# Applying the MLP's norm factor, squared, at the eviction of the down tiles, and moving 16 weight conversions

## The chip, the cores and the metric

The kernel runs as one program on the eight cores of one Trainium2 chip. Each core takes half the tokens (4096) of one of the four sequences and computes the whole layer for them. Cores that work on the second half of a sequence have real context in front of their tokens, the others zeros; the instruction lists are the same. Time is the time of the slowest of the eight cores, in microseconds (us). The engines of a core are TensorE (PE: matmuls; PEld: its weight loads), VectorE (DVE), ScalarE (ACT), GpSimd (POOL) and SyncE (SP); the last two mainly issue DMAs here, SP on a hardware queue (q1), POOL on a software queue (q0).

## What is computed

The reference, cut to what matters for the change:

```
a = rms_norm(x, mix_norm_g)
proj = a @ w_in                       # u_pool, q, k, v
mixed = concat(pool mixer(u_pool), dilated attention mixer(q, k, v))
h = x + mixed @ w_out
c = rms_norm(h, mlp_norm_g)           # h * rsqrt(mean(h*h) + 1e-6) * g
ff = jnp.square(jax.nn.relu(c @ w_up))
h = h + ff @ w_down
```

The norm factor of a token is one positive number r. Since relu(r z) = r relu(z), the square of it is r² relu(z)², so r² may stand behind the down projection instead of r in front of the up-projection.

## The kernel before, in words

A planner in Python (the class Plan and the functions in front of build) writes one list of steps, and each engine's function in build walks this list and emits its part of every step. So the order of the list is the order of each engine's own queue; semaphores join the engines, and an engine works its queue strictly in order.

There are three overlapping stages. **Projection** (up to about 360 us): twelve blocks of 512 tokens are normed and projected. **Attention** (about 361 to 1289 us): 32 head steps of 12 score units, 384 units in all, counted by an index that goes up in twos. For each pair of units PE computes two score banks (L888), ScalarE takes exp (L1117), VectorE multiplies with a bias table (L1313), and PE multiplies with the values one pair later (L975, L981, L985). **MLP and output projection**: eight blocks B of 512 tokens. A block has 8 "o" tiles (step CO, PE L999: mixed @ w_out, one 128-row slice of h each), 32 "u" tiles (CU, L1019: up-projection) and 32 "d" tiles (CD, L1035: down projection, four to an output slice). A tile is 8 matmuls of 512 columns against one 256 KB weight tile. The weight tiles come through a ring of NW = 12 buffers: SP may issue the load of tile w (step LW, L1560) when tile w-12 is done.

The MLP's tiles are fillers of the attention stage: the list mlp_items gives their order, and make_plan sets them to unit indices; what is left after unit 386 follows without attention. The items of block 0 are 8 o tiles from index 102, then item "a" (step CA) and item "n" (step CN), then from index 122 the u tiles. In later blocks the o tiles of block B+1, and its a and n, stand among the d tiles of block B.

The norm of a block: VectorE adds the residual to each o tile (L1342), ScalarE squares the result (L1140), VectorE sums the squares (L1160, L1164, at the end L1168 in step CA). In CN, PE multiplies the sum with ones (L1009), ScalarE takes Ln and Exp (L1145, L1147), and VectorE makes the eight slices of cT, the input of the up-projection, as h times gain times norm factor (L1352). Each matmul of a u tile waits for its slice of cT. ScalarE takes relu of a u tile (L1152), VectorE squares it (L1361), and at the last of four d tiles VectorE adds the bank to h (L1366), which SP stores.

The MLP's weights come as float32 and are converted to bfloat16 in DRAM by 144 DMAs on POOL's queue (step CONV: 16 rows, 256 KB read, 128 KB written each). Of them 104 stand in the projection stage; the last 40, parts of w_down, stand at indices 120 to 164, about 1.7 to each index. POOL issues one when PE has done the score units that stand ahead of it in the list. SP's queue also carries, in list order, the loads of attention values and queries (vsc, qsc, ksc), of the residual of the next block (step XR, L1546, 2 MB), of the next block's mixed input (step LM, L1540, 1 MB), and the stores of attention results (L1527).

## Time and profile before

| | before |
|---|---|
| median of 3 runs | 1732.51 us |
| the three runs | 1623.74, 1732.51, 1814.67 us |
| the profiled execution, its own time | 1625.12 us |
| its span (slowest core, core 0) | 1623.4 us |
| spans of cores 0 to 7 | 1623.4, 1593.5, 1598.2, 1620.6, 1592.5, 1618.9, 1602.2, 1620.6 us |
| core 0 busy: PE, DVE, ACT, POOL | 1529.9 (94%), 818.8 (50%), 699.3 (43%), 206.2 (13%) us |

A busy time is the sum of an engine's instructions in the trace. PE's granted clock is given as a share of full speed: 1.00 is 2.4 GHz, 0.50 is 1.2 GHz. The DMA share is the mean busy share of the core's 16 DMA engines. "Idle before <- X" means that the engine stood still and X was the last thing it waited for.

### The profile page before, as it was taken

The numbers are of one execution on the slowest core, as the hardware profiler recorded it, in microseconds if no ns is written. First come the engines' busy times: TensorE is split into PE (matmuls) and PEld (weight loads), VectorE is DVE, ScalarE is ACT, GpSimd is POOL, SyncE is SP. The second block draws the span as 40 slices with busy tenths as digits, with TensorE's granted clock in tenths as the row PEclk, the third lists the DMA queues.
The fourth block names the chain that finished last, engine by engine and source line by source line (L and its number), as shares of the span: only waits on it lengthen the run. The fifth ranks groups of instructions, "written<-read, shape, count | busy, mean of one in ns | idle before, by whom it ended". The sixth has DMA issues, their size and how long they took to land.

```text
span 1623.4 us, 32965 instructions; the slowest of 8 cores (1592.5 to 1623.4 us)
## 1 busy us (share of the span) xinstructions
PE 1529.9 (94%) x10586; PEld 829.3 (51%) x10768; DVE 818.8 (50%) x1331; ACT 699.3 (43%) x1198; POOL 206.2 (13%) x272
## 2 busy tenths in 40 slices
PE   5999999998778979999999999999999999999999
PEld 2444444447754546555555555555555544444444
DVE  3378777677765435454454445454534533333321
ACT  1867967667844423453244335334422420220220
POOL 1336665550001110000000000000000000000000
PEclk9999999998989989999999999999999999999999
DMA  8989989966839998776684767668666565755553
GB/s 174 193 157 146 164 145 144 196 146 177 279 83 211 223 218 244 221 221 204 177 291 138 217 187 232 186 207 264 178 195 179 187 195 178 250 159 175 174 167 112
DMA packets 175810, 308.06 MB, mean 190 GB/s; under 512 B 40288, under 2 KB 74208, under 8 KB 172064
## 3 DMA queue, kind: packets, MB, share of 16 engines
q1 hardware_dynamic: 165328, 274.03, 57.3%
q0 software_dynamic: 9024, 31.62, 14.4%
q8 instruction: 94, 1.54, 0.4%
q14 instruction: 68, 0.56, 0.1%
q10 hardware_dynamic: 1296, 0.31, 0.1%
HBM read 297.09 MB, written 59.27 MB: 220 GB/s over the span
## 4 chain that ended last, share of the span: by engine, by line
PE 83%; DMA 6%; issue 3%; ACT 2%; SPq 2%; DVE 2%; POOL 0%; DVEq 0%; ACTq 0%; POOLq 0%
PE ps L1035 26%; PE ps L1019 25%; PE ps L926 13%; PE ps L888 6%; PE ps L999 6%; PE ps L981 2%; DMA arena<-wup_bf 2%; PE ps L975 2%; PE ps L985 2%; DMA arena<-xT 2%; DMA ksc<-arena 2%; DMA arena<-wo_bf 1%; PE ps L932 1%; PE ps L899 1%; ACT arena L1117 1%
## 5 line engine op out<-in xcount | busy, mean ns | idle before, releaser
L1019 PE MATMUL ps<-arena 128*128 128x512 bf16 x1980 | 458.1, 381 | 9.6 <-DMA arena<-wup_bf 6.9
L1035 PE MATMUL ps<-arena 128*128 128x512 bf16 x1994 | 460.9, 379 | 3.8 <-DMA arena<-wdn_bf 1.2
L1019 PEld LDWEIGHTS ps<-arena 128*128 128x128 bf16 x2048 | 197.9, 98 | 223.6 <-issue 11.6
L1035 PEld LDWEIGHTS ps<-arena 128*128 128x128 bf16 x2048 | 198.0, 98 | 222.5 <-issue 4.0
L1117 ACT ACTIVATE arena<-ps 128x512 bf16<-128x512 f32 x384 | 210.2, 600 | 227.7 <-PE ps L888 215.8
L926 PE MATMUL ps<-arena 128*128 128x512 bf16 (+1 forms) x1254 | 285.4, 376 | 6.0 <-DVE arena L1188 4.8
L1361 DVE TENSOR_TENSOR arena<-arena 128x512 bf16<-128x512 f32 x256 | 177.0, 693 | 211.4 <-ACT arena L1152 210.7
L1313 DVE TENSOR_TENSOR arena<-arena 128x512 bf16<-128x512 bf16 x384 | 161.6, 429 | 224.4 <-ACT arena L1117 200.1
L1152 ACT ACTIVATE arena<-ps 128x512 f32<-128x512 f32 x256 | 152.8, 597 | 269.9 <-PE ps L1019 259.2
L888 PE MATMUL ps<-arena 128*128 128x128 bf16 (+1 forms) x2048 | 232.8, 216 | 14.2 <-issue 3.6
L926 PEld LDWEIGHTS ps<-arena 128*128 128x128 bf16 x1280 | 123.3, 98 | 150.7 <-issue 8.7
L888 PEld LDWEIGHTS ps<-arena 128*128 128x128 bf16 x2048 | 181.1, 130 | 9.5 <-issue 8.8
L999 PE MATMUL ps<-arena 128*128 128x512 bf16 x484 | 123.4, 386 | 11.9 <-DMA arena<-wo_bf 10.0
L1140 ACT ACTIVATE arena<-arena 128x512 f32<-128x512 f32 x64 | 40.3, 630 | 183.1 <-DVE arena L1342 159.1
L1366 DVE TENSOR_TENSOR arena<-ps,arena 128x512 f32<-128x512 f32 x64 | 44.2, 690 | 113.7 <-PE ps L1035 109.8
L1342 DVE TENSOR_TENSOR arena<-ps,arena 128x512 f32<-128x512 f32 x64 | 44.1, 689 | 94.2 <-PE ps L999 94.0
L999 PEld LDWEIGHTS ps<-arena 128*128 128x128 bf16 x512 | 50.0, 99 | 67.6 <-issue 18.3
L1240 DVE TENSOR_TENSOR arena<-ps,arena 128x512 f32<-128x512 f32 x80 | 66.7, 837 | 22.2 <-PE ps L926 20.8
L1407 POOL TENSOR_TENSOR arena<-arena 128x512 bf16<-128x512 f32 x48 | 65.9, 1376 | 73.3 <-ACT arena L1089 67.8
L1081 ACT ACTIVATE arena<-arena 128x512 bf16<-128x512 f32 x80 | 49.5, 620 | 39.9 <-DVE arena L1240 39.6
L1087 ACT ACTIVATE arena<-ps,small 128x512 f32<-128x512 f32 x80 | 54.4, 680 | 25.9 <-PE ps L932 24.4
L1436 POOL DMA_DIRECT2D wdn_bf<-w_down x64 | 31.6, 496 | 247.6 <-PE ps L888 212.9
(74 smaller groups left out, 1035.8 us busy)
## 6 DMA issues: line engine op xcount, KB each, us to landing
arena<-wup_bf SPq DMA_DIRECT2D x256, 256.0 KB, 3.8
arena<-wdn_bf SPq DMA_DIRECT2D x256, 256.0 KB, 3.1
arena<-vsc SPq DMA_DIRECT2D x64, 384.0 KB, 6.0
arena<-xT SPq DMA_DIRECT2D x8, 2048.0 KB, 9.2
arena<-wo_bf SPq DMA_DIRECT2D x64, 256.0 KB, 3.3
out<-arena SPq DMA_DIRECT2D x64, 256.0 KB, 2.2
arena<-vsc SPq DMA_DIRECT2D x80, 192.0 KB, 4.9
arena<-xT POOLq DMA_DIRECT2D x22, 512.0 KB, 10.3
```

Of the source, the lines that this page charges most:

```text
L888: return e.matmul(o, lhsT=kcols(k["a"], k["j"], p, r, n, wh), rhs=qcols(qr[v_buffer(k["H"] // 2)][k["hh"]], p, r, n), start=True, stop=True)
L926: t = e.matmul(o, lhsT=lhsT, rhs=rhs, start=kt == 0, stop=kt == 7)
L999: t = e.matmul(bank(k["bank"]), lhsT=wring[k["wt"] % NW][:, j, :], rhs=mixb[:, j, :], start=j == 0, stop=j == 7)
L1019: t = e.matmul(bank(k["bank"]), lhsT=wring[k["wt"] % NW][:, j, :], rhs=cT[:, j, :], start=j == 0, stop=j == 7)
L1035: t = e.matmul(bank(k["bank"]), lhsT=wring[k["wt"] % NW][:, j, :], rhs=ffT[:, 8 * q + j, :], start=q + j == 0, stop=q == 3 and j == 7)
L1087: e.activation(out=rsqk[z % 2], in_=bank(k["bank"]), func=AF.Ln, scale=1.0 / 64, bias=eps_t).then_inc(S["mb%d" % k["bank"]], 1)
L1117: e.activation(out=PTr[i % 4], in_=bank(b), func=AF.Exp).then_inc(S["mb%d" % b], 1)
L1152: e.activation(out=rl[k["u"] % 2], in_=bank(k["bank"]), func=AF.Relu).then_inc(S["mb%d" % k["bank"]], 1)
L1240: e.tensor_tensor(out=o, in0=x, in1=y, op=ALU.mult).then_inc(S["mb%d" % bk], 1)
L1313: e.tensor_tensor(out=o, in0=x, in1=y, op=ALU.mult).then_inc(S["p_mul"], 1)
L1361: e.tensor_tensor(out=ffT[:, k["f"], :], in0=r, in1=r, op=ALU.mult).then_inc(S["ff"], 1)
L1407: e.tensor_tensor(out=o.rearrange("p (a r) -> p r a", r=4), in0=r4(raw[z % 4]), in1=r4(rsqk[z % 2]), op=ALU.mult).then_inc(S["z_mul_k"], 1)
```

## The change

1. VectorE no longer makes cT in step CN. Instead ScalarE writes each slice of cT in step CO, as a copy of h scaled with the gain (function Copy, float32 to bfloat16), in front of its squaring. PE's u tiles wait only for these copies.
2. ScalarE's second step in CN takes exp(-ln(...)), which is r², into one of two buffers (rstc).
3. At the last of four d tiles VectorE first multiplies the bank with r² into one of the two relu buffers, then adds that to h. It was one addition. ScalarE's relu of the first two u tiles of a block waits for the last addition of the block before.
4. In block 0, "a" and "n" stand behind u tiles 3 and 7. The u tiles of block 0 begin at index 112, not 122; the spread up to index 198 ends where it did.
5. Sixteen of the 40 late conversions stand at indices 100 to 114, two at each; the other 24 at 116 to 158.
6. The squares have one buffer instead of two. POOL issues the small load hvt after the first loads of x, and poolwv three blocks of x later.

The diff, cut to its core (a line "..." marks what is left out):

```
 def mlp_items():
-    items = [("o", 0, m, 0) for m in range(8)] + [("a", 0, 0, 0), ("n", 0, 0, 0)]
+    items = [("o", 0, m, 0) for m in range(8)]
     for B in range(8):
-        items += [("u", B, f, 0) for f in range(32)]
+        for f in range(32):
+            items.append(("u", B, f, 0))
+            if B == 0 and f in (3, 7):
+                items.append(("an"[f // 7], 0, 0, 0))
...
-    for (x, y), (lo, hi) in zip(zip(cuts, cuts[1:]), ((122, 198), (199, 294), (295, 386))):
+    for (x, y), (lo, hi) in zip(zip(cuts, cuts[1:]), ((112, 198), (199, 294), (295, 386))):
         fill += spread(items[x:y], lo, hi)
-    conv_at = {}
-    left = 144 - P.n["conv"]
+    conv_at = {idx: 2 for idx in range(100, 116, 2)}
+    left = 144 - P.n["conv"] - 16
     for k in range(left):
-        idx = 120 + 2 * (k * 23 // left)
+        idx = 116 + 2 * (k * 22 // left)
         conv_at[idx] = conv_at.get(idx, 0) + 1
...
             elif kind == "CO":
                 ew.wait_ge(S["mb%d" % k["bank"]], k["use"] + 1)
                 B, m = k["B"], k["m"]
-                if m == 1 and B:
+                h = hT[B % 2][:, m, :]
+                if k["ct_free"]:
+                    ew.wait_ge(S["wc"], k["ct_free"])
+                e.activation(out=cT[:, m, :], in_=h, func=AF.Copy, scale=gmlp[:, m:m + 1]).then_inc(S["c_nm"], 1)
+                if m < 2 and B:
                     ew.wait_ge(S["c_ac"], B)
-                elif m > 1 or B:
-                    ew.wait_ge(S["c_add"], 6 * B + (0 if m == 0 else max(1, m - 2)))
-                e.activation(out=sqc[k["m"] % 2], in_=hT[k["B"] % 2][:, k["m"], :], func=AF.Square).then_inc(S["c_sq"], 1)
+                elif m >= 2:
+                    ew.wait_ge(S["c_add"], 6 * B + m - 1)
+                e.activation(out=sqc if m else acc, in_=h, func=AF.Square).then_inc(S["c_sq"], 1)
             elif kind == "CN":
...
-                e.activation(out=rstc, in_=rstc, func=AF.Exp, scale=-0.5).then_inc(S["c_rs"], 1)
+                e.activation(out=rstc[B % 2], in_=rstc[B % 2], func=AF.Exp, scale=-1.0).then_inc(S["c_rs"], 1)
             elif kind == "CU":
...
+                if k["B"] and k["f"] < 2:
+                    ew.wait_ge(S["d_h"], 8 * k["B"])
                 e.activation(out=rl[k["u"] % 2], in_=bank(k["bank"]), func=AF.Relu).then_inc(S["mb%d" % k["bank"]], 1)
...
-            elif kind == "CN":
-                ew.wait_ge(S["c_rs"], k["B"] + 1)
-                if k["ct_free"]:
-                    ew.wait_ge(S["wc"], k["ct_free"])
-                for m in range(8):
-                    e.scalar_tensor_tensor(out=cT[:, m, :], in0=hT[k["B"] % 2][:, m, :], scalar=gmlp[:, m:m + 1], in1=rstc,
-                                           op0=ALU.mult, op1=ALU.mult).then_inc(S["c_nm"], 1)
...
             elif kind == "CD":
                 if k["q"] == 3:
-                    h = hT[k["B"] % 2][:, k["m"], :]
+                    B, m = k["B"], k["m"]
+                    h, scaled = hT[B % 2][:, m, :], rl[m % 2]
                     ew.wait_ge(S["wc"], k["wt"] + 1)
-                    e.tensor_tensor(out=h, in0=bank(k["bank"]), in1=h, op=ALU.add).then_inc(S["mb%d" % k["bank"]], 1)
+                    ew.wait_ge(S["c_rs"], B + 1)
+                    e.tensor_tensor(out=scaled, in0=bank(k["bank"]), in1=rstc[B % 2], op=ALU.mult).then_inc(S["mb%d" % k["bank"]], 1)
+                    ew.wait_ge(S["mb%d" % k["bank"]], k["use"] + 1)
+                    e.tensor_tensor(out=h, in0=scaled, in1=h, op=ALU.add).then_inc(S["d_h"], 1)
```

**PE's queue at the norm of block 0.** L999 (L1003 in the changed kernel) is an o tile, L1009 (L1013) the norm's matmul, L1019 (L1023) a u tile, L888 (L892) scores, L975, L981 and L985 (L979, L985 and L989) the products with the values. Before:

```order
L999 MATMUL ps<-arena 128x512 x16
L985 MATMUL ps<-arena 128x128 x8
L888 MATMUL ps<-arena 128x128 x8
L1009 MATMUL ps<-arena,onesm 128x512
L981 MATMUL ps<-arena 128x2x32 x16
L888 MATMUL ps<-arena 128x64 x16
```

Changed, from the same last two o tiles on:

```order
L1003 MATMUL ps<-arena 128x512 x16
L989 MATMUL ps<-arena 128x128 x8
L892 MATMUL ps<-arena 128x128 x8
L985 MATMUL ps<-arena 128x2x32 x16
L892 MATMUL ps<-arena 128x64 x16
L1023 MATMUL ps<-arena 128x512 x24
L989 MATMUL ps<-arena 128x128 x8
```

Before, the first u tile stands 13 rows behind the norm's matmul; now three u tiles stand 5 rows behind the last o tile, and the norm's matmul comes only after the eighth u tile.

**SP's queue around the residual load of block 1.** L1546 (L1551) loads the residual, L1560 (L1565) weight tiles, L1503, L1520 and L1522 (L1508, L1525, L1527) attention values, L1484 (L1489) keys, L1540 (L1545) the mixed input. Before:

```order
L1503 DMA arena<-vsc 128x1536 x4
L1492 DMA arena<-qsc 64x1024
L1520 DMA arena<-vsc 128x4x192
L1522 DMA arena<-vsc 128x768
L1520 DMA arena<-vsc 128x192
L1522 DMA arena<-vsc 128x768
L1484 DMA arena<-ksc 128x2048
L1527 DMA mixs<-arena 128x512
L1560 DMA arena<-wup_bf 128x1024 x4
L1546 DMA arena<-xT 128x4096
L1560 DMA arena<-wup_bf 128x1024
```

Changed:

```order
L1551 DMA arena<-xT 128x4096
L1565 DMA arena<-wup_bf 128x1024 x2
L1508 DMA arena<-vsc 128x1536 x4
L1565 DMA arena<-wup_bf 128x1024 x2
L1545 DMA arena<-mixs 128x8x512
L1565 DMA arena<-wup_bf 128x1024 x2
L1497 DMA arena<-qsc 64x1024
L1525 DMA arena<-vsc 128x4x192
L1527 DMA arena<-vsc 128x768
L1525 DMA arena<-vsc 128x192
L1527 DMA arena<-vsc 128x768
L1489 DMA arena<-ksc 128x2048
```

Before, the residual stood behind the values, the keys and four weight tiles; now it stands ahead of the values and keys, with six weight tiles between.

## Rows read from the trace of the kernel before

**Rows 1.** Spans and mean granted clock of two cores

```profile
core 0: 1623.4 us, clock 0.982
core 1: 1593.5 us, clock 0.988
```

**Rows 2.** Windows of core 0: from:to length, busy (count) by engine, clock, DMA share, GB/s

```profile
440.00:467.60 27.60, 22.54 (x233) 14.51 (x237) 16.53 (x30) 12.67 (x24) 0.00 (x0) 0.94 0.34 100
467.60:487.30 19.70, 10.50 (x155) 9.85 (x155) 13.58 (x27) 10.90 (x20) 0.91 (x2) 0.74 0.31 80
487.30:520.60 33.30, 32.79 (x266) 19.28 (x270) 20.26 (x34) 18.65 (x35) 5.91 (x13) 1.00 0.98 213
520.60:532.00 11.40, 4.78 (x12) 1.78 (x13) 1.72 (x5) 1.20 (x3) 0.00 (x0) 0.71 0.80 193
585.50:601.00 15.50, 5.52 (x35) 3.25 (x36) 1.39 (x3) 1.40 (x3) 0.00 (x0) 0.67 0.96 249
440.00:620.00 180.00, 146.62 (x1292) 91.64 (x1315) 87.25 (x154) 74.34 (x133) 18.37 (x38) 0.91 0.77 181
```

**Rows 3.** Waits of PE, core 0, 440 to 640 us: total, times, longest

```profile
PE ps L999 <- DMA arena<-wo_bf: 10.0, 1, 10.0
PE ps L1019 <- DMA arena<-wup_bf: 6.9, 1, 6.9
PE ps L981 <- DVE arena L1168: 5.2, 1, 5.2
PE ps L975 <- DVE arena L1313: 3.7, 1, 3.7
...
PE ps L1035 <- DMA arena<-wdn_bf: 1.2, 1, 1.2
```

**Rows 4.** Chain of waits, one piece: start, length, what

```profile
498.50 28.47 DMA arena<-wup_bf
```

**Rows 5.** DMA issues, whole span: count, KB each, median us to landing

```profile
arena<-wup_bf SPq DMA_DIRECT2D x256, 256.0 KB, 3.8
...
arena<-xT SPq DMA_DIRECT2D x8, 2048.0 KB, 9.2
```

**Rows 6.** DMA issues, 487 to 500 us

```profile
arena<-xT SPq DMA_DIRECT2D x1, 2048.0 KB, 27.6
```

**Rows 7.** DMA, 490 to 600 us: POOL's queue (packets, MB, share of 16 engines), its issues

```profile
q0 software_dynamic: 1024, 4.20, 26.2%
...
wdn_bf<-w_down POOLq DMA_DIRECT2D x28, 128.0 KB, 8.7
```

**Rows 8.** Waits of PE, core 1, 440 to 640 us

```profile
PE ps L1009 <- DVE arena L1168: 4.7, 1, 4.7
...
PE ps L1019 <- DMA arena<-wup_bf: 2.4, 1, 2.4
```

**Rows 9.** Groups of instructions: count, busy us, mean ns, idle before

```profile
L1019 PE MATMUL ps<-arena 128*128 128x512 bf16 x1980 | 458.1, 381 | 9.6 <-DMA arena<-wup_bf 6.9
...
L1117 ACT ACTIVATE arena<-ps 128x512 bf16<-128x512 f32 x384 | 210.2, 600 | 227.7 <-PE ps L888 215.8
...
L1240 DVE TENSOR_TENSOR arena<-ps,arena 128x512 f32<-128x512 f32 x80 | 66.7, 837 | 22.2 <-PE ps L926 20.8
...
L1081 ACT ACTIVATE arena<-arena 128x512 bf16<-128x512 f32 x80 | 49.5, 620 | 39.9 <-DVE arena L1240 39.6
```

**Rows 10.** Instructions by line: count, shortest/median/longest ns, first and last start us

```profile
L1352 DVE SCALAR_TENSOR_TENSOR arena<-arena,small x64: 722/747/753, 475.1 to 1497.0; 128x512 bf16<-128x512 f32 x64
L1093 ACT ACTIVATE arena<-ps,small x32: 662/670/688, 119.1 to 363.4; 128x512 bf16<-128x512 f32 x32
```

**Rows 11.** Waits of PE, core 0, 620 to 1624 us

```profile
PE ps L888 <- ACT arena L1117: 1.0, 5, 0.2
```

**Rows 12.** Timeline, core 0: start, length, engine, line, operation, count, idle before

```profile
1.56 0.68 POOL L1370 DMA_DIRECT2D hvb<-c_hv  x1 [0.86 <-POOLq L664]
...
497.80 0.55 SPq L1546 DMA_DIRECT2D arena<-xT  x1
...
1620.35 0.69 DVE L1366 TENSOR_TENSOR arena<-ps,arena 128x512 f32<-128x512 f32 x1 [6.21 <-PE ps L1035]
```

More of the change, by code:

```diff
@@ L548, in mlp_item @@
         P.bump("c_rs")
-        P.bump("c_nm", 8)
-        P.add("CN", B=B, bank=bank, use=use, ct_free=TILE_AT[("u", B - 1, 31, 0)] + 1 if B else 0)
+        P.add("CN", B=B, bank=bank, use=use)
         return
@@ L556, in mlp_item @@
         P.bump("c_sq")
+        P.bump("c_nm")
         assert P.total["y_mul"] >= 7
-        P.add("CO", B=B, m=m, wt=w, bank=bank, use=use)
+        P.add("CO", B=B, m=m, wt=w, bank=bank, use=use, ct_free=TILE_AT[("u", B - 1, 31, 0)] + 1 if B else 0)
     elif what == "u":
@@ L575, in mlp_item @@
             P.banks.append(bank)
+            P.bump("d_h")
             P.bump("st%d" % ((B % 2) * 8 + m), 16)
@@ L792, in build @@
     rl = [C.take(2048, F32) for _ in range(2)]
-    rstc = C.take(2048, F32)
-    sqc = [C.take(2048, F32) for _ in range(2)]
+    rstc = [C.take(2048, F32) for _ in range(2)]
+    sqc = C.take(2048, F32)
     acc = C.take(2048, F32)
@@ L1135, in act @@
                 B, m = k["B"], k["m"]
-                if m == 1 and B:
+                h = hT[B % 2][:, m, :]
[3 more added lines that the diff above has]
+                if m < 2 and B:
                     ew.wait_ge(S["c_ac"], B)
-                elif m > 1 or B:
-                    ew.wait_ge(S["c_add"], 6 * B + (0 if m == 0 else max(1, m - 2)))
-                e.activation(out=sqc[k["m"] % 2], in_=hT[k["B"] % 2][:, k["m"], :], func=AF.Square).then_inc(S["c_sq"], 1)
+                elif m >= 2:
+                    ew.wait_ge(S["c_add"], 6 * B + m - 1)
+                e.activation(out=sqc if m else acc, in_=h, func=AF.Square).then_inc(S["c_sq"], 1)
             elif kind == "CN":
-                ew.wait_ge(S["c_on"], k["B"] + 1)
-                if k["B"]:
-                    ew.wait_ge(S["c_nm"], 8 * k["B"])
-                e.activation(out=rstc, in_=bank(k["bank"]), func=AF.Ln, scale=1.0 / D, bias=eps_t).then_inc(S["mb%d" % k["bank"]], 1)
+                B = k["B"]
+                ew.wait_ge(S["c_on"], B + 1)
+                if B >= 2:
+                    ew.wait_ge(S["d_h"], 8 * (B - 1))
+                e.activation(out=rstc[B % 2], in_=bank(k["bank"]), func=AF.Ln, scale=1.0 / D, bias=eps_t).then_inc(S["mb%d" % k["bank"]], 1)
                 ew.wait_ge(S["mb%d" % k["bank"]], k["use"] + 1)
-                e.activation(out=rstc, in_=rstc, func=AF.Exp, scale=-0.5).then_inc(S["c_rs"], 1)
+                e.activation(out=rstc[B % 2], in_=rstc[B % 2], func=AF.Exp, scale=-1.0).then_inc(S["c_rs"], 1)
             elif kind == "CU":
@@ L1156, in add_square @@
         ew.wait_ge(S["c_sq"], 8 * B + m + 1)
-        if m == 1:
-            if B:
-                ew.wait_ge(S["c_ac"], B)
-            e.tensor_tensor(out=acc, in0=sqc[0], in1=sqc[1], op=ALU.add).then_inc(S["c_add"], 1)
-            return
-        ew.wait_ge(S["c_add"], 6 * B + m - 1)
+        if m > 1:
+            ew.wait_ge(S["c_add"], 6 * B + m - 1)
         if m < 7:
-            e.tensor_tensor(out=acc, in0=acc, in1=sqc[m % 2], op=ALU.add).then_inc(S["c_add"], 1)
+            e.tensor_tensor(out=acc, in0=acc, in1=sqc, op=ALU.add).then_inc(S["c_add"], 1)
             return
@@ L1167, in add_square @@
             ew.wait_ge(S["c_on"], B)
-        e.tensor_tensor(out=accb, in0=acc, in1=sqc[1], op=ALU.add).then_inc(S["c_ac"], 1)
+        e.tensor_tensor(out=accb, in0=acc, in1=sqc, op=ALU.add).then_inc(S["c_ac"], 1)
     def dve(e):
@@ L1378, in pool @@
                                     in_=xT[0, :, 1024 * s:1024 * s + 1024]).then_inc(S["xp%d" % s], 16)
+                    e.dma_start(out=hvt, in_=c_hv).then_inc(S["hvc"], 16)
                     continue
+                if b == 3:
+                    e.dma_start(out=poolwv, in_=pool_w.rearrange("g c d -> c g d")).then_inc(S["ld_pool"], 16)
                 if b == 1:
-                    e.dma_start(out=poolwv, in_=pool_w.rearrange("g c d -> c g d")).then_inc(S["ld_pool"], 16)
                     ew.wait_ge(S["wl_v0"], 16)
@@ L1563, in sp @@
                     B, m = k["B"], k["m"]
-                    ew.wait_ge(S["mb%d" % k["bank"]], k["use"] + 1)
+                    ew.wait_ge(S["d_h"], 8 * B + m + 1)
                     e.dma_start(out=out[B, m], in_=hT[B % 2][:, m, :]).then_inc(S["st%d" % ((B % 2) * 8 + m)], 16)
```

1 line of the change is left out of this document (removed).

## The prediction

> **What bounds the kernel now.** I read the spans of the cores first, then busy time by window, then what PE waited for, then the DMA issues of the stretch that stood out.
>
> PE is busy for 94% of the span. From 620 us to the end it waits for almost nothing: the only group of waits over half a microsecond is 1.0 us [rows 11]. So nothing that the change does to ScalarE or VectorE in blocks 1 to 7 can bring time; it can only cost some. What can be won lies where PE stands: between 440 and 620 us, 146.6 of 180 us busy at a mean clock of 0.91 [rows 2]. Three holes matter there, on the slowest core:
>
> - 467.6 to 487.3 us, the norm of block 0. PE waits 5.2 us for VectorE's last sum of squares (L1168) and 3.7 us for a bias multiplication (L1313) [rows 3], which stands in VectorE's queue behind the eight instructions that make cT, the first of them at 475.1 us, 0.747 us each [rows 10]. PE is busy 10.5 us at clock 0.74 [rows 2].
> - 520.6 to 532.0 us: 6.9 us for an up-projection weight tile [rows 3], whose load took 28.5 us from its issue at 498.5 us [rows 4]; the median is 3.8 us [rows 5]. The clock is 0.71, with 4.8 us busy [rows 2].
> - 574 and 585.5 to 601.0 us: 1.2 and 10.0 us for weight tiles [rows 3], in the second one 5.5 us busy at clock 0.67 [rows 2].
>
> After each stand the granted clock is nearer its lower level (1.2 GHz) than 2.4 GHz, so a hole costs more than its idle time. In the DMA share the two kinds of hole differ: 0.31 in the first, but 0.98 ahead of the second and 0.96 in the third [rows 2]. The first is a chain of dependences with DMA engines at rest, the others are a full DMA system.
>
> **What each part is worth**, against the profiled execution's own time, 1625.1 us. That stands 0.1% above the fastest of the three runs shown and 6.2% below their median of 1732.5 us; the forecast is for executions like the profiled one.
>
> *The norm chain of block 0 leaves PE's path.* Instead of waiting for sum, matmul, Ln, Exp and cT, PE finds score units and then u tiles, whose inputs are ScalarE's copies, done one by one behind the o tiles. The norm's matmul comes after the eighth u tile, its factor is wanted only at the first down eviction. Idle time gone: 5.2 + 3.7 = 8.9 us. Clock: 10.5 us of work at 0.74 would be 7.8 at 1.00, so 2.7 us. Together 11.6 us. That the u tiles begin ten indices earlier fills this hole; it adds no PE work, as the number of tiles is the same.
>
> *Sixteen conversions go to indices 100 to 114.* In 490 to 600 us 28 of them took 26.2% of all DMA time on POOL's queue [rows 7], so 0.262 x 110 / 28 = 1.03 us of the whole DMA system each, 16.5 us for sixteen. Their new place is about 443 to 487 us, where the share is 0.34 and 0.31 [rows 2], so 18.2 + 13.6 = 31.8 us of DMA time lie free: they fit, with half left. The stretch behind has 16.5 us less to move.
>
> *Order on SP's queue.* The tile that stood 28.5 us was issued directly behind the 2 MB residual, which took 27.6 us [rows 6] and 9.2 us in the median of the eight [rows 5]; ahead of both stood values, keys and four tiles. In the changed order the residual goes out with little ahead of it, and values, mixed input and keys follow spread over six tiles. The tile behind the residual should then land in some 10 to 15 us (9.2 for the residual, 3.8 for itself), while the ring of twelve gives it over 20.
>
> What is at stake in these two is idle 6.9 + 1.2 + 10.0 = 18.1 us, and clock (1 - 0.71) x 4.8 = 1.4 and (1 - 0.67) x 5.5 = 1.8, so 21.3 us. How much stays? Upper end: all of it. Lower end: none. Core 1 runs the same list and has 2.4 us of DMA waits [rows 8], where it gets over the stretch without the other stand: its span is 30 us shorter [rows 1]. But the slow core will have 139 us of DMA (0.77 x 180) and some 147 us of PE work [rows 2] to fit into what was 180, so both are nearly full, and a queue so full leaves some waits. I take 6 us, nearer to core 1 than to the whole. Gain: 15.3 us.
>
> *Rows of work that change engine.* VectorE loses 64 x 0.747 = 47.8 us [rows 10] and gains 64 multiplications of a bank with r². The trace has two prices for a product or sum that reads a bank: 0.69 us, as the down addition itself [rows 12], and 0.84 us, L1240 with its mixed access patterns [rows 9]; the form here is the first's, so 64 x 0.69 = 44.2 us. The bank is given back after that one instruction, as before. ScalarE gains 64 copies, between 0.62 us (L1081, from SBUF) [rows 9] and 0.67 us (L1093, the same function with a scale, from a bank) [rows 10]; from SBUF, so 0.62, 39.7 us. All are costed at nothing for PE: VectorE stays at half its time, ScalarE goes from 43 to 45%, and of the 227.7 us for which ScalarE stood before its exps, 215.8 were waits for PE [rows 9], so the exps follow PE and not PE the exps. If this cover were gone the price is that of the slower rival below. The second wait that is added, relu of the first two u tiles for the last down addition, has a whole u tile of PE in front of it: 458.1 us for 1980 matmuls are 1.85 us for eight [rows 9], against 0.69 + 0.68 of VectorE.
>
> *Ends.* The last eviction is two instructions in series: plus 0.68 us at the very end, behind an instruction that nothing hides [rows 12]. At the start the first x loads no longer wait for hvt's issue, 0.68 us [rows 12], and PE's first wait is for x. These two cancel; each is bounded by nothing and about 1 us.
>
> Sum: 11.6 + 15.3 = 26.9 us. 1625.1 - 26.9 = 1598.2 us.
>
> **A rule weighed against this.** The residual was issued at 497.8 us [rows 12] and landed after 27.6 us [rows 6], at 525.4; the late tile, next on the same queue, landed at 498.5 + 28.5 = 527.0 [rows 4], 1.6 us behind. The Trainium skill, page "DMA: Bandwidth & Descriptors", section "Queues, rings and completion order", says that on each DMA engine the descriptors of a hardware queue are taken in ring order, and that an engine takes turns between the queues that have work. The trace agrees with the first half. By that rule conversions on POOL's queue never stand in front of a weight tile, they only take turns with it, and what delays it is what SP itself has queued ahead; moving them would bring less than I count. Whether that holds is rival B.
>
> **Rivals.**
>
> *B. The DMA stands stay.* What makes tiles late is SP's own traffic (residual, values, keys), all of which is still there, on one queue and in order. For: the landing of the tile right behind the residual. Against: a quarter of the DMA time in the stretch is conversions, and a queue that takes turns with another is slowed by it. Then only the chain goes: 1625.1 - 11.6 = 1613.5 us.
>
> *C. The chain's gain is eaten too.* PE, no longer held at 467 us, asks for tiles sooner while DMA is full, and waits longer later: the holes move and add up to what they were. For: share 0.98 ahead of the second hole. Against: 31.8 us of free DMA time ahead. Some 1622 us.
>
> *D. Everything goes.* No DMA wait stays, 11.6 + 21.3 us, and up to 3 us more come from the start and from work in the first hole that was slower than its mean clock tells: 1589 to 1592 us.
>
> *E. Slower: ScalarE's queue holds back the exps.* The copy stands in front of the square between the exps of two units, and with a single square buffer the square also waits for VectorE's sum. In the 56 o tiles or so that run beside attention this delays the next exps by 0.62 us each, 35 us, and by 0.68 more where VectorE is late, 73 us in all. It decides if PE's lead over the exps is under that delay. With the gain above: 1633 to 1671 us. For: PE's only waits after 620 us are for exps. Against: they are 1.0 us in total [rows 11].
>
> **How the numbers follow.** Forecast (for 2 to 14 us of DMA stands left, 1594 to 1606 us, with D's extra down to 1591) 0.58; B 0.14; C 0.09; D 0.12; E 0.07. The likeliest gives 1598 us. The range 1588 to 1620 us takes in the forecast, D and B, 0.84. A measurement of this kernel tells about 2% from no change: under 1592.6 us is faster, over 1657.6 us slower. D, and 0.14 of the forecast's cases (few us left, with the extra), give 0.26 for faster. Of E only the upper part is over 2%: 0.04 for slower. Within: 0.70.
>
> **What would show it.** Right: no wait of PE for L1168's successor between 465 and 490 us; clock near 1.00 from 470 us on; share of DMA 0.6 or more between 443 and 487 us; waits for wup_bf, wo_bf and wdn_bf together under 10 us on every core; the cores' spans closer together than now, as the fast ones have only the chain to win. B would show as DMA waits of 15 us and more with landings above 20 us behind the residual; C the same with more; E as waits of L892 for the exps or of the value products for the bias multiplication, hundreds of them, from 600 us on. I am wrong on the cover if PE's idle time from 620 us to the end exceeds today's by more than 3 us.

## The result, and the profile after

The changed kernel takes 1609.12 us in the median of its runs (1608.04 to 1611.23); the kernel before, beside it on the same chip, has undisturbed runs at 1623.74 and 1624.43. The ratio is 0.990, with a 95% interval of 0.989 to 0.992: some 15 us, or 1.0%, within 2% and clearly not zero. The forecast was 26.9 us, 1.65%. The time lies in the range, but a good two fifths of the gain did not come. (Some runs took up to 1884.71 us, with some of their cores at a lower granted clock; every median and ratio here leaves them out.)

The profiled execution took 1611.23 us. Two of its cores, the fastest and the slowest, against [rows 1]:

```profile
core 1: 1587.5 us, clock 0.990
...
core 3: 1609.5 us, clock 0.987
```

The eight spans lay between 1592.5 and 1623.4 us and now lie between 1587.5 and 1609.5. At the slow end 14 us went, at the fast end 5: most of the gain is something that only slow cores had to lose.

What PE waited for on core 3 from 430 to 640 us, after (total, times, longest; answers to [rows 3]):

```profile
PE ps L892 <- ACT arena L1121: 6.9, 7, 4.7
PE ps L985 <- DMA arena<-vsc: 5.3, 1, 5.3
...
PE ps L1023 <- DMA arena<-wup_bf: 2.1, 1, 2.1
...
PE ps L1003 <- DVE arena L1349: 1.5, 2, 1.0
PE ps L1039 <- DVE arena L1349: 1.3, 1, 1.3
```

The waits for the sum and for the bias multiplication are gone (5.2 and 3.7 us), and of 18.1 us for weight tiles 2.1 are left. Two waits are new. One is 5.3 us for attention's values (vsc), a DMA. The other is on every core: the scores (L892) wait for the exps (L1121), 4.7 us in one stand (a *stand* is a stretch in which PE stands still), where before no such wait was longer than 0.8 us. It is the surprise of this case. On core 1, which waits for no tile and no value at all:

```profile
PE ps L892 <- ACT arena L1121: 7.5, 7, 4.7
...
PE ps L1003 <- DVE arena L1349: 1.5, 2, 1.0
PE ps L1039 <- DVE arena L1349: 1.3, 1, 1.3
```

That is 10.3 us for ScalarE and VectorE around the norm. The same core before had 9.9 us of them: 4.7 for the sum [rows 8], 3.7 for the bias multiplication, 1.2 for exps, 0.3 for a residual add (the eviction of attention's output, waited for in both kernels, is left out). The norm's stand did not go; it changed its name.

Windows of core 3 after (columns as in [rows 2], which they answer to):

```profile
440.00:460.00 20.00, 15.04 (x147) 9.14 (x144) 10.19 (x18) 9.50 (x18) 3.51 (x8) 0.83 0.49 96
460.00:480.00 20.00, 14.77 (x118) 8.15 (x117) 11.20 (x21) 12.59 (x22) 3.31 (x7) 0.91 0.69 142
...
520.00:540.00 20.00, 12.61 (x78) 6.45 (x77) 5.38 (x10) 5.49 (x11) 1.28 (x3) 0.83 0.92 244
440.00:620.00 180.00, 159.76 (x1394) 95.55 (x1391) 90.03 (x160) 86.37 (x154) 19.44 (x40) 0.95 0.80 195
```

PE is busy 159.8 of the 180 us instead of 146.6, at a clock of 0.95 instead of 0.91. In 460 to 480 us the DMA share is 0.69, where core 0 before had 0.34 in the same 20 us: the conversions went where the engines had been idle. The window of 460 to 480 us holds the stand for the exps, that of 520 to 540 us the one for the values.

**The first new wait, step by step.** Timeline of core 3 after (start, length, engine, line, operation, tiles, count, idle before and its releaser). L1349 is the residual add of an o tile, L1143 the new copy, L1148 the square, L1171 the sum, L1131 the Ln of attention's denominators:

```profile
468.18 0.61 PE L892 MATMUL ps<-arena 128*128 128x128 bf16 x8
468.55 0.68 DVE L1349 TENSOR_TENSOR arena<-ps,arena 128x512 f32<-128x512 f32 x1
469.32 0.72 ACT L1143 ACTIVATE arena<-arena,small 128x512 bf16<-128x512 f32 x1 [1.29 <-DVE arena L1349]
469.95 0.61 ACT L1148 ACTIVATE arena<-arena 128x512 f32<-128x512 f32 x1
470.52 0.72 ACT L1143 ACTIVATE arena<-arena,small 128x512 bf16<-128x512 f32 x1
471.52 0.63 ACT L1148 ACTIVATE arena<-arena 128x512 f32<-128x512 f32 x1 [0.28 <-DVE arena L1171]
472.18 1.08 ACT L1131 ACTIVATE arena<-ps 64x512 f32<-64x512 f32 x2
473.28 1.08 ACT L1121 ACTIVATE arena<-ps 128x512 bf16<-128x512 f32 x2
...
474.02 1.18 PE L892 MATMUL ps<-arena 128*128 128x64 bf16 x16 [4.67 <-ACT arena L1121]
```

Read it backwards. The scores need a bank that the exps of 473.28 give back. On ScalarE's queue those exps stand behind two Lns, and these behind copy and square of the last two o tiles, the first of which waits for a residual add. The second square waits also for VectorE's sum, as there is one square buffer now where there were two. From the residual add to the exps it takes 4.7 us. The same place before, on core 0:

```profile
466.71 0.68 DVE L1342 TENSOR_TENSOR arena<-ps,arena 128x512 f32<-128x512 f32 x1
...
467.57 0.61 PE L888 MATMUL ps<-arena 128*128 128x128 bf16 x8
...
470.50 1.08 ACT L1117 ACTIVATE arena<-ps 128x512 bf16<-128x512 f32 x2
...
472.03 0.69 DVE L1168 TENSOR_TENSOR arena<-arena 128x512 bf16<-128x512 f32 x1
473.42 1.01 PE L981 MATMUL ps<-arena 128*128 128x64 bf16 x16 [5.24 <-DVE arena L1168]
...
474.24 1.16 PE L888 MATMUL ps<-arena 128*128 128x64 bf16 x16
```

There it took 3.8 us, and the exps were ready long before PE came: PE stood at the norm's matmul (it has no record of its own on this core, so its wait is booked to the next one, L981). From the end of one score unit to the next were 474.24 - 468.18 = 6.1 us; now they are 474.02 - 468.79 = 5.2 us. The 5.2 us of the first stand brought 0.9.

**The second new wait.** SP's queue on core 3 after (L1551 the residual, L1545 the mixed input, L1565 weight tiles), and PE at the end of it:

```profile
484.56 0.42 SPq L1551 DMA_DIRECT2D arena<-xT  x1
...
494.78 4.56 SPq L1545 DMA_DIRECT2D arena<-mixs  x1
499.43 10.10 SPq L1565 DMA_DIRECT2D arena<-wup_bf  x2
...
530.31 1.01 PE L985 MATMUL ps<-arena 128*128 128x64 bf16 x16 [5.27 <-DMA arena<-vsc]
```

The issue of two weight tiles takes 10.1 us, 9.3 of it for the first, at a DMA share of 0.96 (500 to 520 us), so the values (L1527) go out only at 511.0 and 513.4 us and land 19.1 and 18.2 us later.

Two groups of the page after (count, busy us, mean ns, idle before), against the prices taken in [rows 9, 10, 12]:

```profile
L1143 ACT ACTIVATE arena<-arena,small 128x512 bf16<-128x512 f32 x64 | 46.2, 722 | 153.3 <-DVE arena L1349 153.3
L1368 DVE TENSOR_TENSOR arena<-ps,arena 128x512 f32<-128x512 f32 x64 | 44.2, 690 | 123.4 <-PE ps L1039 123.3
```

The multiplication costs the 0.69 us that I took; the copy lasts 0.722 us, not 0.62.

### The profile page after: what moved, and what is told of

It is laid out like the page before. It is cut to its first block, busy times and chain, and to the rows that moved or that the text cites. A ratio compares the mean times of both kernels' runs of the same rounds, so it can differ in the third digit from the quotient of the medians.

```text
span 1609.5 us, 33276 instructions; the slowest of 8 cores (1587.5 to 1609.5 us)
## 1 busy us (share of the span) xinstructions
PE 1539.3 (96%) x10768; PEld 827.0 (51%) x10768; DVE 821.3 (51%) x1331; ACT 739.3 (46%) x1262; POOL 206.3 (13%) x272
## 4 chain that ended last, share of the span: by engine, by line
PE 87%; DMA 5%; issue 3%; ACT 2%; DVE 2%; SPq 1%; POOL 0%; DVEq 0%; ACTq 0%; POOLq 0%
PE ps L1039 27%; PE ps L1023 26%; PE ps L930 13%; PE ps L1003 7%; PE ps L892 6%; PE ps L985 2%; PE ps L989 2%; DMA arena<-xT 2%; PE ps L979 2%; DMA ksc<-arena 1%; DMA arena<-vsc 1%; PE ps L936 1%; ACT arena L1121 1%; PE ps L903 1%; SPq L1565 1%
## 5 line engine op out<-in xcount | busy, mean ns | idle before, releaser
L1039 PE MATMUL ps<-arena 128*128 128x512 bf16 x2048 | 467.0, 379 | 2.1 <-DVE arena L1349 1.6
L1023 PE MATMUL ps<-arena 128*128 128x512 bf16 x2048 | 465.5, 381 | 2.1 <-DMA arena<-wup_bf 2.1
L1121 ACT ACTIVATE arena<-ps 128x512 bf16<-128x512 f32 x384 | 210.8, 598 | 220.9 <-PE ps L892 207.5
L1023 PEld LDWEIGHTS ps<-arena 128*128 128x128 bf16 x2048 | 198.1, 98 | 219.3 <-issue 8.4
L892 PE MATMUL ps<-arena 128*128 128x128 bf16 (+1 forms) x2048 | 236.2, 215 | 14.5 <-ACT arena L1121 7.5
L892 PEld LDWEIGHTS ps<-arena 128*128 128x128 bf16 x2048 | 182.8, 129 | 17.1 <-issue 16.6
L1003 PE MATMUL ps<-arena 128*128 128x512 bf16 x512 | 125.9, 384 | 6.0 <-DVE arena L1343 3.2
L1143 ACT ACTIVATE arena<-arena,small 128x512 bf16<-128x512 f32 x64 | 46.2, 722 | 153.3 <-DVE arena L1349 153.3
L1349 DVE TENSOR_TENSOR arena<-ps,arena 128x512 f32<-128x512 f32 x64 | 44.1, 689 | 71.8 <-PE ps L1003 71.6
L1003 PEld LDWEIGHTS ps<-arena 128*128 128x128 bf16 x512 | 49.7, 99 | 59.7 <-issue 10.1
## 6 DMA issues: line engine op xcount, KB each, us to landing
arena<-xT POOLq DMA_DIRECT2D x22, 512.0 KB, 10.4
```

Source lines behind the costliest of these rows:

```text
L892: return e.matmul(o, lhsT=kcols(k["a"], k["j"], p, r, n, wh), rhs=qcols(qr[v_buffer(k["H"] // 2)][k["hh"]], p, r, n), start=True, stop=True)
L1003: t = e.matmul(bank(k["bank"]), lhsT=wring[k["wt"] % NW][:, j, :], rhs=mixb[:, j, :], start=j == 0, stop=j == 7)
L1023: t = e.matmul(bank(k["bank"]), lhsT=wring[k["wt"] % NW][:, j, :], rhs=cT[:, j, :], start=j == 0, stop=j == 7)
L1039: t = e.matmul(bank(k["bank"]), lhsT=wring[k["wt"] % NW][:, j, :], rhs=ffT[:, 8 * q + j, :], start=q + j == 0, stop=q == 3 and j == 7)
L1121: e.activation(out=PTr[i % 4], in_=bank(b), func=AF.Exp).then_inc(S["mb%d" % b], 1)
```

## The experiments

A *segment* below runs on one core from its first o tile to its last scores, worked out from the starts of the records; it holds everything in dispute but the start and the end. A core is *clean* where it waits there no more than 0.5 us for weight tiles and values. Ratios are to the kernel before on the same chip, with 95% intervals; experiments ran on several chips, so they are compared by these ratios.

**The two parts apart.** The changed kernel with the old table of conversions:

```
-    conv_at = {idx: 2 for idx in range(100, 116, 2)}
-    left = 144 - P.n["conv"] - 16
+    conv_at = {}
+    left = 144 - P.n["conv"]
...
-        idx = 116 + 2 * (k * 22 // left)
+        idx = 120 + 2 * (k * 23 // left)
```

> The changed kernel with its 40 late conversions where they stood before (indices 120 to 164); all else as changed. Theory 1 (the conversions' move freed the DMA system of the stretch 490 to 600 us): the slower cores wait again for weight tiles, 10 us or more between 500 and 620 us, the slowest core ends 8 to 15 us later than the changed kernel's, ratio to the kernel before 0.995 to 1.000. Theory 2 (SP's own queue order did it, conversions on the other queue matter little): waits for tiles stay under 4 us, ratio 0.990 as for the change.

The kernel before with the new table alone, the same lines the other way round:

> The kernel before with nothing changed but the place of the conversions: sixteen at indices 100 to 114, the rest at 116 to 158. Theory 1: the waits for weight tiles on the slow cores fall from 18 us to under 8 us, the 9 us hole at the norm of block 0 stays; ratio 0.993 to 0.996. Theory 2: tile waits stay at 15 us and more, ratio 0.998 to 1.002.

Measured: norm and order without the conversions 1607.48 us, 0.9935 (0.9917 to 0.9953); the conversions alone 1603.83 us, 0.9908 (0.9891 to 0.9926), more than the 0.993 to 0.996 that I expected. The conversions alone give what the whole change gives. On the slowest core of that kernel:

```profile
PE ps L1009 <- DVE arena L1168: 4.7, 1, 4.7
PE ps L975 <- DVE arena L1313: 3.9, 1, 3.9
```

Both stands of the norm are there in full, and of 17 to 19 us for weight tiles at most 4.1 are left on any core. The segment of the slow cores fell from between 836 and 838 us to 818 at most.

In the first of the two kernels neither theory held whole. Its slow cores have 5.5 to 9.4 us of DMA waits, but at most 4.2 of them for weight tiles; the rest is for values. So the tile waits nearly go without one conversion moved, and 10.5 us by the one half and 15 by the other are 15 by both: the remedies overlap. That the new order on SP's queue is what does it is argued, not shown, as no run has this order without the new norm. What speaks for it: between 490 and 600 us the weight tiles of these cores land after 13.2 to 14.1 us in the median, not much sooner than the 14.0 to 15.8 us on the slow cores before, but the longest landing fell from between 27.3 and 31.2 us to between 20.4 and 22.3.

**A second run of each.** The changed kernel as it is:

> The changed kernel as it stands, to have it on the same chip as the kernels beside it. Both theories: ratio 0.989 to 0.992, first o tile to last score matmul 812 us on cores with no DMA wait, more by their DMA waits on the others; 6.5 to 7.5 us of waits for exp.

The conversions alone:

> The kernel before with only the conversions moved, again, beside the kernels that follow. Both theories: ratio 0.990 to 0.993; 813 to 815 us from the first o tile to the last score matmul on cores without DMA waits; it is the mark against which the norm's part of the change is worth what is left over.

Measured: 1604.38 us, 0.9916 (0.9893 to 0.9939), and 1602.24 us, 0.9896 (0.988 to 0.9912). In neither pair is the norm's part, beside the moved conversions, worth anything that can be told from zero. Clean segments tell it more finely: 813.2 to 814.7 us with the conversions alone (five cores of two executions), 811.7 to 813.5 with the whole change (four cores of two). About 1 us, of which 0.8 goes again at the end. On the other cores it is less than nothing: the mean segment of all eight is 815.8 and 815.9 us with the conversions alone, 818.0 and 816.7 us with the whole change, where the values are late.

**What holds the exps back?** First the copies go from ScalarE to VectorE, behind the residual add:

```
-                e.activation(out=cT[:, m, :], in_=h, func=AF.Copy, scale=gmlp[:, m:m + 1]).then_inc(S["c_nm"], 1)
...
+                ew.wait_ge(S["mb%d" % k["bank"]], k["use"] + 1)
+                e.tensor_scalar(out=cT[:, k["m"], :], in0=h, scalar1=gmlp[:, k["m"]:k["m"] + 1], scalar2=None,
+                                op0=ALU.mult).then_inc(S["c_nm"], 1)
```

> The changed kernel with the eight scaled copies of a block made by VectorE right behind the residual addition instead of by ScalarE. Theory 1 (ScalarE's copies between the exps hold PE up in the o tiles of block 0: 6.9 us of waits for exp, the longest 4.7 us): waits for exp fall to 2 us or less, every core ends 3 to 6 us earlier, ratio 0.986 to 0.988. Rival (the hole comes from the norm's sum and the values' eviction, whoever copies): the hole stays at 4 us or more, now behind VectorE, ratio 0.990 or worse.

Measured: 1609.2 us, 0.9953 (0.9934 to 0.9972): slower than the change, by its clean segments too (815.4 and 816.5 us, against 811.7 to 813.5). The stand grew to 5.5 us. On the slowest core, from the residual add through the last square ahead of the Lns to the exps:

```profile
470.30 0.68 DVE L1346 TENSOR_TENSOR arena<-ps,arena 128x512 f32<-128x512 f32 x1
...
474.06 0.63 ACT L1145 ACTIVATE arena<-arena 128x512 f32<-128x512 f32 x1 [1.17 <-DVE arena L1168]
...
475.82 1.09 ACT L1121 ACTIVATE arena<-ps 128x512 bf16<-128x512 f32 x2
```

The square waits 1.17 us for the sum, which waits behind VectorE's copy. The chain runs through both engines: two copies of 0.49 us on VectorE now lie ahead of the sums, and from the residual add to the exps it takes 5.5 us, not 4.7. Then the same operation goes to GpSimd, which has time:

```
+            elif kind == "CO":
...
+                e.tensor_scalar(out=cT[:, m, :], in0=hT[B % 2][:, m, :], scalar1=gmlp[:, m:m + 1], scalar2=None,
+                                op0=ALU.mult).then_inc(S["c_nm"], 1)
```

> The changed kernel with the scaled copies made by GpSimd, so that neither ScalarE's nor VectorE's queue carries them. Theory 1 (what ScalarE has more to do between the exps of block 0's o tiles is the new hole): waits for exp fall from 7 us to 4 us or less, the longest from 4.7 to 2 us or so, first o tile to last score matmul 808 to 810 us on cores without DMA waits, ratio 0.985 to 0.988. Rival (the norm's serial chain of addition, square and sum makes the hole, as the copies on VectorE left it at 5.5 us): the longest wait stays above 4 us, ratio 0.990 or worse; if GpSimd slows VectorE or delays the first u tile, worse still.

Measured: 1604.8 us, 0.9913 (0.989 to 0.9937), no change, and the stand is still 4.66 us (slowest core):

```profile
466.53 0.63 ACT L1145 ACTIVATE arena<-arena 128x512 f32<-128x512 f32 x1 [1.89 <-DVE arena L1168]
...
468.12 0.63 ACT L1145 ACTIVATE arena<-arena 128x512 f32<-128x512 f32 x1 [0.96 <-DVE arena L1168]
...
470.61 1.18 PE L892 MATMUL ps<-arena 128*128 128x64 bf16 x16 [4.66 <-ACT arena L1121]
```

ScalarE stands 1.89 and 0.96 us for VectorE's sum where it had copied. My theory that the copies are the delay fell for this run: without them the one square buffer takes just as long. So, with the copies back on ScalarE, a second square buffer (the block's r² tile, still free then):

```
-                elif m >= 2:
-                    ew.wait_ge(S["c_add"], 6 * B + m - 1)
-                e.activation(out=sqc if m else acc, in_=h, func=AF.Square).then_inc(S["c_sq"], 1)
+                elif m >= 3:
+                    ew.wait_ge(S["c_add"], 6 * B + m - 2)
...
+                e.activation(out=(sqc if m % 2 else rstc[B % 2]) if m else acc, in_=h, func=AF.Square).then_inc(S["c_sq"], 1)
```

> The changed kernel with a second buffer for the squares (every other square goes to the norm factor's buffer that is free then), so that ScalarE's square no longer waits for VectorE's sum of the one before. Theory 1 (the copies themselves are the delay, the wait for the sum adds 0.3 us at each second tile): the longest wait for exp falls from 4.7 to 3.8 to 4.4 us, the whole by 1 us at most, ratio as for the changed kernel within 0.1%. Rival (the single buffer's serial chain is the delay): it falls under 3 us, the stretch gets 2 us or more shorter.

Measured: 1603.76 us, 0.9911 (0.9888 to 0.9933); the stand is 4.0 us on every core, 0.7 less, between theory and rival. Each of the two edits leaves the other's delay in the chain. So both at once, copies on GpSimd and two buffers:

> The changed kernel with both edits at once: copies on GpSimd and two square buffers. Theory A (the exps slip by the copy and by the shared square buffer, and each hides the other): ScalarE's part before the exps is again that of the kernel before, so the exps that the scores wait for begin 3.8 us after the residual add of the last pair's first o tile (4.7 in the changed kernel, 4.7 with copies moved alone, 4.35 with two buffers alone), the pair ahead of them begins 1.5 us after its o tiles' first matmul (2.7, 2.7, 2.3), and the longest wait of PE for exps is 4.7 - 0.9 - 1.2 = 2.6 us. Clean cores then need 810 us from the first o tile to the last scores instead of 812, and the time is 1 to 2 us lower. Theory B (the slip comes from the changed order of the instructions, not from their number): the wait stays at 4.0 us, as with two buffers alone, and the time at that of the changed kernel.

Measured: 1601.57 us, 0.9895 (0.9875 to 0.9915). Residual add and exps of the same place, slowest core:

```profile
461.94 0.69 DVE L1348 TENSOR_TENSOR arena<-ps,arena 128x512 f32<-128x512 f32 x1
...
465.74 1.09 ACT L1121 ACTIVATE arena<-ps 128x512 bf16<-128x512 f32 x2
...
466.48 1.17 PE L892 MATMUL ps<-arena 128*128 128x64 bf16 x16 [2.66 <-ACT arena L1121]
```

From residual add to exps it is 3.80 us again, as in the kernel before, and the longest stand is 2.7 us on every core. That settles the mechanism of the long stand: of the 4.7 us, 2.0 are copy and shared buffer together (0.9 in this pair of o tiles, the rest handed down from the pair ahead), and 2.7 are exps that even the old chain would not have had ready. The time hardly followed (0.9895, against 0.9904 and 0.9916 for the change), and the segment shows why. From the first o tile to the first u tile PE needs 24.8 us in the mean of the cores, 29.1 in the changed kernel; from there to the first down tile 80.7 instead of 78.0. Seven of the eight cores now wait 2.2 to 5.9 us for the values, where five waited 0.9 to 5.3. What PE gains on the dependence, DMA takes.

**Cover instead of a shorter chain.** The u tiles begin at index 110, so that some stand on PE's queue ahead of the scores that wait:

```
-    for (x, y), (lo, hi) in zip(zip(cuts, cuts[1:]), ((112, 198), (199, 294), (295, 386))):
+    for (x, y), (lo, hi) in zip(zip(cuts, cuts[1:]), ((110, 198), (199, 294), (295, 386))):
```

> The changed kernel with the up-projection tiles from index 110 instead of 112, so that three of them stand in PE's queue ahead of the scores that wait for the exps behind the last squares. Theory 3 (the hole of the norm only changed its cause: with the sum gone from PE's queue, PE runs into the exps that stand behind two square chains and two Lns on ScalarE; tiles in front of it cover it): the 4.7 us wait for exp falls under 1 us, the stretch on cores without DMA waits from 812 to 807 to 809 us, ratio 0.987 to 0.989. Rival: the first u tile waits for its last copy instead, 2 us or more, and the stretch gains under 2 us.

Measured: 1600.44 us, 0.9892 (0.9875 to 0.9909). The long stand is gone on every core. PE's waits on the fastest one:

```profile
PE ps L892 <- ACT arena L1121: 2.8, 7, 1.3
...
PE ps L1023 <- ACT arena L1163: 1.5, 1, 1.5
PE ps L1023 <- DVE arena L1349: 0.9, 1, 0.9
```

Half of the stand comes back as 1.5 us for a relu, which stands behind the same exps, and 0.9 for a residual add. On other cores the values take up to 6.0 us and a tile up to 4.6.

**The second new wait.** The residual of block 1 is loaded at tile 20 of block 0 and not at tile 4, behind the values:

```
-        if B < 7 and m == 4:
+        if B < 7 and m == (20 if B == 0 else 4):
```

In the changed kernel, in the one with the copies on GpSimd, and in the one with u tiles from 110:

> The changed kernel with the 2 MB residual load of block 1 issued at up-projection tile 20 instead of 4, so behind the attention values and the mixed input. Theory 1 (the values are late, 5.3 us on the slow cores, because the residual stands in front of them on SP's queue): the wait for values goes, no other DMA wait over 3 us takes its place, the slow cores end 4 to 6 us earlier, ratio 0.987 to 0.989. Rival (the DMA system is simply full, 139 us of work): the wait moves to later tiles, in sum 5 us or more as now, ratio 0.990.

> The copies on GpSimd and the residual load of block 1 at up-projection tile 20. If both effects are real and add up: DMA waits under 4 us on every core, ratio 0.982 to 0.986. If the copies' place does not matter: 0.988, as with the residual alone.

> Tiles from 110 and the residual load of block 1 at up-projection tile 20. If both are separate causes: cores without DMA waits 807 to 809 us, no wait for values over 2 us, ratio 0.983 to 0.986. If the earlier tiles only ask sooner for a full DMA system: tile waits of 4 us and more, ratio 0.988.

Measured: 1600.32 us, 0.9887 (0.9869 to 0.9904); 1599.62 us, 0.9883 (0.9862 to 0.9903); 1598.2 us, 0.9874 (0.9857 to 0.989). No core of the three waits for values. The mean segment falls by 3.0 to 3.8 us each time (818.0 to 814.2, 815.3 to 812.3, 814.1 to 810.6; against the changed kernel's second run, 816.7, the first is 2.5). Up to 4.2 us for one weight tile stay on a slow core, and the second ratio missed the 0.982 to 0.986 that I had hoped for, the third the 0.983 to 0.986.

**All of it.** u tiles from 110, two square buffers, late residual:

> As the one before, with the second square buffer too. If the single buffer's chain still costs where tiles cover the exps: 1 us less again (waits of the o tiles for VectorE's addition under 1.2 us, first o to first u tile 1 us shorter). If the cover is enough: the same as the one before within 0.1%.

> The best version again, on the same chip as the two others: 0.987 of the kernel before, between 0.985 and 0.989, as in its first runs; segment 804.5 to 807 us on clean cores. It is the one to hold e14 against.

And with the copies on GpSimd too:

> The best version so far (u tiles from 110, two square buffers, late residual) with the copies on GpSimd too. With theory A the exps come 1.5 to 2 us sooner; the waits of PE for a relu (1.1 us) and for exps (longest 1.4) go, and clean cores need 803 to 805 us instead of 804.5 to 806.6: 1 to 2 us less in the time. But u tiles read the copies at once now, and a copy on GpSimd takes 1.6 to 1.8 us instead of 0.7: rival, the first u tile waits 1 to 2 us for it, and the time is the same or 1 us higher than with the copies on ScalarE.

Measured: the first 1597.33 us, 0.987 (0.9852 to 0.9887), and again 1595.4 us, 0.9851 (0.9834 to 0.9867); with GpSimd's copies 1593.58 us, 0.9847 (0.9811 to 0.9882). These are the best versions, 22 to 26 us under the kernel before beside them. In the second run of the first, one core still waits 1.9 us for values. The last two can't be told apart by time. On the fastest core of the last PE waited for:

```profile
PE ps L892 <- ACT arena L1121: 2.5, 7, 0.8
PE ps L1023 <- POOL arena L1419: 1.3, 2, 1.2
```

The relu's wait is gone, and the slower copy on GpSimd (L1419) shows as 1.3 us: theory and rival both hold in part. Its one clean core takes 802.7 us for the segment, against 811.7 to 813.5 in the changed kernel.

## Why the prediction was right or wrong

**What bounds the kernel: right.** The gain came from PE's stands between 440 and 620 us, mostly on slow cores.

**The norm chain leaves PE's path, 11.6 us: the failed step.** Both waits that I priced did vanish. What failed is what I said of their place: "All are costed at nothing for PE", with the exps said to follow PE. I had that from ScalarE's idle time over the whole span, 215.8 of 227.7 us of it for PE [rows 9], and from PE's waits after 620 us [rows 11]. Neither speaks of the 20 us in question, where PE stood at the norm's matmul and so could show no other wait. Worked out per stand: the first was credited with 5.2 us, of which at most 3.0 were there (exps at 470.5, so scores at 471.2 in place of 474.2), since PE would have met the exps next; 2.0 of these the change took itself, by the copy and by halving the square buffers, and 0.9 came. For the second, 3.7 us, PE got back 2.5 us of residual adds (1.5 + 1.3 against 0.3) and 1 to 2 us of smaller waits for exps. Of the residual adds 1.5 us stand at the o tiles of block 0 and fall to 0.3 with both copies and buffer undone; the 1.3 us stand at a down tile after 520 us and go only where the u tiles begin at 110, so there the tiles' places decide, and not the copy. The 2.7 us for the clock assumed that no stand follows. In sum some 1 us in the segment, and next to nothing after the end's price.

I did name the copies' place between the exps and the single square buffer, in rival E, but priced both only for blocks 1 to 7 and as a loss against before, not as a limit of the gain. Neither was in any term of the sum.

**Sixteen conversions, and SP's order, 15.3 us: right in size.** The conversions alone gave 0.9908 and 0.9896, about 15 and 17 us. I had left 6 us of tile waits; up to 4.1 stayed. They fitted into free DMA time, with a share of 0.69 in 460 to 480 us. But the term counted two remedies as one, and either alone takes most of the tile waits; that the size came out is in part luck. In the full change 16.0 us of tile waits went on the slowest core and at most 2.7 us are left on any, but PE waits 3.4 to 5.3 us for the values on the slow cores. Here a part of the step failed: of the residual that "goes out with little ahead of it, and values, mixed input and keys follow" I asked only what became of the weight tile behind it, and the values behind it were late. This wait was worth 2.5 to 3.8 us of the mean segment. The two tiles behind the residual landed after 15.9 and 15.0 us on core 3, at or over the end of my 10 to 15.

**Rival B and the rule: the first half held, the conclusion didn't.** Order within SP's queue does decide: values behind the residual were late, values ahead of it were not, but for 1.9 us on one core of one run and 0.3 on one of another. But conversions on the other queue delay tiles too. With SP's order untouched and the conversions moved, POOL's queue and the issues of weight tiles in 490 to 600 us, slowest core, against [rows 7]:

```profile
q0 software_dynamic: 676, 2.74, 14.9%
...
arena<-wup_bf SPq DMA_DIRECT2D x20, 256.0 KB, 10.4
```

POOL's queue has 14.9% instead of 26.2%, and twenty tiles land in 10.4 us in the median; twenty in the same stretch of the kernel before took:

```profile
arena<-wup_bf SPq DMA_DIRECT2D x20, 256.0 KB, 13.6
```

By this row alone the slow cores differ (10.3 to 13.7 us before, 9.9 to 11.4 now). All weight tiles of the stretch tell it better: in the median 14.0 to 15.8 us before and 9.3 to 11.7 now, the longest 27.3 to 31.2 us and 18.0 to 21.6.

The Trainium skill, page "DMA: Bandwidth & Descriptors", section "Queues, rings and completion order", has an engine take turns between its queues packet by packet. These rows agree with it, though they don't show the turns themselves: SP's queue isn't blocked by POOL's, but it is slowed. B counted the turns as no delay at all, and is refuted.

**Rival C, PE meets DMA sooner: true in the small.** It took 2.5 to 3.8 us of the mean segment, from the change as from two later edits, until the residual moved. D asked for both terms in full and fell with the first.

**Work that changes engine.** The multiplication was 0.690 us as taken, the copy 0.722, over my upper end of 0.67. ScalarE's busy time still rose by just 40.0 us (699.3 to 739.3), where I had 39.7, as the square behind a copy starts 0.63 us after it; that is 46% of the span, not my 45. From 640 us on PE waits 2.0 us on core 3 (1.1 for a multiplication, 0.6 for exps, 0.3 for a residual add), against 1.3 us on core 0 before (0.8 for exps, 0.5 for a down addition), within the 3 us more that I had named as the sign of lost cover. Blocks 1 to 7 keep their cover; rival E is refuted.

**Ends: right at the end, open at the start.** From the last scores to the end it takes 0.8 us more (339.7 to 340.5 in the mean of the cores); the other kernels with the new down eviction have 340.5 to 340.8. PE's first scores come 1.1 us sooner (357.5 to 356.4), but their time differs by as much between executions of one kernel (357.5, 355.6 and 355.1 with the old start, 356.4 and 353.9 for the change), so that no run resolves what the start is worth.

**The signs that I had named.** No wait for the sum, weight tiles under 10 us, spans closer together (22 us apart, not 31): held. Clock near 1.00 from 470 us on: missed on core 3 at the two new waits, 0.83 in 470 to 480 and in 520 to 540; between them and from 540 to 620 it is 1.00. Share of DMA of 0.6 or more between 443 and 487: as good as held, 0.59 on core 3.

**What stays open.** Which cores are slow changes from one execution to the next, and why they get less from DMA was not tested. The tile waits of up to 5.4 us that some cores keep in the best versions were not taken apart. Whether GpSimd's copies are worth anything beside the other edits is within the intervals.

## What to carry to other kernels

A wait that ends last hides the one behind it: before its idle time is counted as won, walk the other queues through those few microseconds and ask when each next instruction of the waiting engine would have been released, with the change's own additions to that chain and the buffers it gives up. Averages over the span can't tell that: 95% of ScalarE's idle time before the exps was for PE, and still the exps held PE up here. Where two delays lie in parallel in a chain, an edit to one alone shows little or nothing (0 and 0.7 of 2.0 us here); undo both before you rule either out, and give cover by independent work a try, which is one number here.

## What the runs showed of the hardware

- ScalarE's Copy with a scale per partition, 128x512, f32 to bf16, lasts 0.722 us where the square behind it lasts 0.615 us, but takes up only 0.63 us of the queue (469.32 to 469.95 us).
- The same product takes 0.486 us on VectorE (mean of 64) and 1.774 us on GpSimd. With the u tiles from 112 PE waited for none of the copies on GpSimd; with u tiles from 110 it waited 1.3 us. From the page of the first of these kernels:

```profile
L1417 POOL TENSOR_SCALAR arena<-arena,small 128x512 bf16<-128x512 f32 x64 | 113.5, 1774 | 820.3 <-DVE arena L1346 808.0 <-PE ps L892 12.3
```

- The issue of a weight tile on SP takes 0.320 us in the median of the span, but one of them took 9.3 us where the DMA share was 0.96 (shortest, median and longest ns of the two issues at 499.4 us, core 3 after). SP's list then runs late by itself, before any landing time. That the full DMA system is what holds the issue up was not tested.

```profile
L1565 SPq DMA_DIRECT2D arena<-wup_bf x2: 717/5006/9295, 499.4 to 508.8; - x2
```
